# Expert stage of a hybrid decoder step: token rows transposed by VectorE in 32x32 squares, value transposes moved inside the next gate and up products

## What was changed

From the third tile on, the rows of a tile are not transposed by TensorE: VectorE transposes them from where the gather put them straight to `xT`, in 16 instructions of eight 32x32 squares each (32 partitions, 256 elements each). Twelve of them run at the end of the VectorE body two tiles ahead, four at the start of the next body, behind the copy of the transposed value. The first two tiles go through TensorE as before. The value's two transposes on TensorE move from behind a tile's gate and up products to the middle of the next tile's. The row gathers are issued one body earlier. The copy of the second half of the second slice's down weights moves from VectorE to ScalarE.

```diff
+        def x_ready(s):
+
+            return 2 * min(s + 1, 2) + 16 * max(s - 1, 0)
...
             def rows_in(s):
                 if s >= 2:
                     g.wait_ge(who_in[s % 2], 16 * (s // 2))
-                    g.wait_ge(xT_ps, s - 1)
+                    g.wait_ge(xT_sb, x_ready(s - 2))
...
             def body(s):
-                if s > 0:
-                    rows_in(s + 1)
                 if s + 2 <= MOST:
-                    list_in(s + 2)
+                    rows_in(s + 2)
+                if s + 3 <= MOST:
+                    list_in(s + 3)
...
             dve.wait(g, "listed")
+            list_in(2)
             dve.wait(g, "slots")
...
         def down_copy(eng, copy, n, s):
...
-            if s >= 2:
-                eng.wait_ge(dn_ps, s)
+            eng.wait_ge(dn_ps, s)
...
             def transposes(s):
...
                 if s > 0:
-                    t.wait_ge(xT_sb, s)
+                    t.wait_ge(xT_sb, x_ready(s - 1))
...
             def gate_up(s):
...
-                t.wait_ge(xT_sb, s + 1)
+                t.wait_ge(xT_sb, x_ready(s))
...
                 for k in range(KD):
+                    if s > 0 and k == 4:
+                        act_transposes(s - 1)
                     if s > 0 and k % 4 == 0:
                         t.wait_ge(gu_two[k // 4], s)
...
             def body(s):
                 gate_up(s)
                 if s > 0:
-                    act_transposes(s - 1)
-                transposes(s + 1)
-                if s > 0:
                     down(s - 1)
-                elif s == 0:
+                else:
+                    transposes(1)
                     dve.wait(t, "slots")
...
             def tail(s):
                 act_transposes(s)
                 down(s)
-                t.wait_ge(xT_sb, s + 2)
...
         def moe_scalar(a):
...
                 if s > 0:
-                    down_copy(a, copy, 0, s)
+                    for n in range(2):
+                        down_copy(a, copy, n, s)
                     out(s - 1)
...
+            def x_turn(s, quarters):
+
+                if s > MOST:
+                    return
+                p = s % 2
+                v.wait_ge(x_in[p], 16 * (s // 2 + 1))
+                v.wait_ge(gu_ps, s - 1)
+                rows = xin[p].rearrange("n (k b c) -> n b k c", k=KD, b=4)
+                for b in quarters:
+                    for n in range(4):
+                        v.transpose(xT[p][32 * b:32 * b + 32, :, 32 * n:32 * n + 32], rows[32 * n:32 * n + 32, b]).then_inc(xT_sb, 1)
...
                 else:
                     a_copy(s - 1)
+                    x_turn(s + 1, (3,))
                 gate_up_copy(v, v.tensor_copy, 1, s + 1)
-                x_copy(s + 1)
+                if s == 0:
+                    x_copy(1)
                 v.wait_ge(silu_sb, s + 1)
                 if s >= 2:
                     v.wait_ge(aT_ps, s - 1)
                 v.tensor_tensor(hh_[p][:, :], sg[p][:, :], ps[2 + p][:, FE:2 * FE], ALU.mult).then_inc(h_sb, 1)
-                if s > 0:
-                    down_copy(v, v.tensor_copy, 1, s)
+                x_turn(s + 2, (0, 1, 2))
                 if s == 1:
                     split_rows()
```

More of the change, by code:

```diff
@@ L2103, in emit @@
         x_in, y_out = ([sem(f"{n}{p}") for p in range(2)] for n in ("x_in", "y_out"))
-        y_half, xT_half, silu_set = sem("y_half"), sem("xT_half"), sem("silu_set")
+        y_half, silu_set = sem("y_half"), sem("silu_set")
+        def x_ready(s):
+            return 2 * min(s + 1, 2) + 16 * max(s - 1, 0)
         xT_ps, xT_sb, gu_ps, silu_sb, h_sb, aT_ps, aT_sb, dn_ps, y_sb = (sem(n) for n in (
@@ L2190, in tail @@
                             g.indirect_dma_start(ya_far[i][j][half_], None, ys_halves, bass.IndirectOffsetOnAxis(ap=pos_far[:, half_, i, j:j + 1], axis=0)).then_inc(far_in[i], 16)
-                g.wait_ge(x_in[(s + 1) % 2], 16 * ((s + 1) // 2 + 1))
+                for n in (s + 1, s + 2):
+                    if n <= MOST:
+                        g.wait_ge(x_in[n % 2], 16 * (n // 2 + 1))
             g.wait_ge(h2_out, 16 * 9)
@@ L2378, in x_copy @@
                     v.wait_ge(gu_ps, s - 1)
-                v.tensor_copy(xT[p][:, 0:4, :].rearrange("p k n -> p (k n)"), ps[0][:, :]).then_inc(xT_half, 1)
-                v.wait_ge(xT_half, s + 1)
+                v.tensor_copy(xT[p][:, 0:4, :].rearrange("p k n -> p (k n)"), ps[0][:, :]).then_inc(xT_sb, 1)
                 v.tensor_copy(xT[p][:, 4:8, :].rearrange("p k n -> p (k n)"), ps[1][:, :]).then_inc(xT_sb, 1)
+            def x_turn(s, quarters):
[8 more added lines that the diff above has]
+                        v.transpose(xT[p][32 * b:32 * b + 32, :, 32 * n:32 * n + 32], rows[32 * n:32 * n + 32, b]).then_inc(xT_sb, 1)
             def a_copy(s):
```

## The computation

```python
hg = jnp.einsum('td,edf->tef', t, w_gate)      # 1024 -> 256
hu = jnp.einsum('td,edf->tef', t, w_up)        # 1024 -> 256
act = jax.nn.silu(hg) * hu * combine[..., None]
out = jnp.einsum('tef,efd->td', act, w_down)   # 256 -> 1024
```

## Baseline

| what | value |
|---|---|
| time, median of 3 runs | 1124.18 us (1122.35 to 1125.21) |
| the profiled execution's own time, and its span | 1123.22 us, 1121.4 us |
| TensorE busy | 1028.8 us (92%) |
| VectorE busy | 582.7 us (52%) |
| ScalarE busy | 355.5 us (32%) |
| GpSimd busy | 232.2 us (21%) |
| DMA, mean over the span | 158 GB/s |

### One profiled run, no edit

One profiled execution on the slowest core, in us unless ns is written; L12 is line 12 of the kernel. 1 busy time (PEld: TensorE's weight loads), 2 busy tenths in 40 slices (PEclk: granted clock), 3 DMA queues, 4 the chain that ended last, 5 costly groups with the idle time before them and its releaser, 6 DMA issues. The chain is left out here.

```text
span 1121.4 us, 15597 instructions
## 1 busy us (share of the span) xinstructions
PE 1028.8 (92%) x5452; PEld 607.6 (54%) x5452; DVE 582.7 (52%) x1300; ACT 355.5 (32%) x729; POOL 232.2 (21%) x374
## 2 busy tenths in 40 slices
PE   3899999899999889977998999999968999999995
PEld 3466666544587677766887545344433333333342
DVE  3243345777334865567894253456675433323348
ACT  6121221103411264342232433333212433333333
POOL 0100000058342244413111100002232211112350
PEclk9899999989999889797998899999959999999998
DMA  9685626201011420026771920031267767799674
GB/s 332 203 214 195 236 64 235 76 39 76 38 15 30 84 71 1 1 85 238 264 271 25 350 83 20 38 106 65 67 170 273 271 238 245 247 335 361 210 282 162
DMA packets 126997, 177.10 MB, mean 158 GB/s; under 512 B 37471, under 2 KB 81748, under 8 KB 126905
## 3 DMA queue, kind: packets, MB, share of 16 engines
q1 hardware_dynamic: 117510, 147.03, 39.4%
q0 software_dynamic: 6496, 18.96, 5.0%
q10 hardware_dynamic: 2906, 10.02, 2.2%
HBM read 129.06 MB, written 45.85 MB: 156 GB/s over the span
## 5 line engine op out<-in xcount | busy, mean ns | idle before, releaser
L371 PE MATMUL bank<-hw 128*128 128x344 f32 x576 | 170.8, 459 | 3.8 <-ACT hw L555 3.8
L371 PEld LDWEIGHTS bank<-hw 128*128 128x128 f32 x576 | 110.5, 193 | 62.5 <-issue 6.3
L2252 PE MATMUL bank<-hw,H 128*64 (+1 forms) x608 | 136.6, 603 | 2.4 <-DVE H L2381 2.4
L456 PE MATMUL bank<-hw 128*128 128x512 f32 x256 | 115.6, 608 | 4.3 <-ACT qkvT L583 4.3
L2759 PE MATMUL bank<-hw 128*128 128x512 f32 x232 | 106.5, 602 | 0.5 <-DVE hw L1975 0.5
L2252 PEld LDWEIGHTS bank<-hw,H 128*64 128x64 f32 x608 | 44.1, 139 | 90.2 <-issue 90.1
L456 PEld LDWEIGHTS bank<-hw 128*128 128x128 f32 x256 | 64.6, 256 | 51.0 <-issue 32.6
L2364 ACT ACTIVATE hw<-hw 128x2048 f32 x19 | 36.3, 1912 | 112.1 <-PE bank L2252 89.7
L2273 PE MATMUL bank<-yy,H 128*64 (+1 forms) x160 | 69.3, 598 | 2.2 <-ACT H L2343 2.2
L2387 DVE COPY H<-bank 128x256 f32<-128x256 f32 x19 | 8.1, 424 | 110.9 <-PE bank L2233 110.9
L2273 PE MATMUL bank<-V,H 128*64 128x512 f32 x144 | 65.7, 599 | 0.0
(11 more groups left out here) (590 smaller groups left out, 1896.5 us busy)
## 6 DMA issues: line engine op xcount, KB each, us to landing
ys_d<-ZO SPq DMA_DIRECT2D x18, 1024.0 KB, 13.0
yy<-in_w_down SPq DMA_DIRECT2D x16, 1024.0 KB, 11.4
hw<-in_w_gate SPq DMA_DIRECT2D x16, 1024.0 KB, 7.8
hw<-in_w_up SPq DMA_DIRECT2D x16, 1024.0 KB, 11.4
ys_d<-H ACTq DMA_DIRECT2D x19, 512.0 KB, 6.6
hw<-in_w_in SPq DMA_DIRECT2D x4, 2048.0 KB, 8.8
yy<-in_w_ada SPq DMA_DIRECT2D x4, 2048.0 KB, 8.4
hw<-in_w_ada SPq DMA_DIRECT2D x8, 1024.0 KB, 12.0
```

What stands on the lines that cost most here:

```text
L371: mm = t.matmul(ps[3 * (m % 2) + s][:, 0:SEG], w_ring[:, q % 2, k, (m % 4) * P:(m % 4 + 1) * P], hT[:, k, s * SEG:(s + 1) * SEG], start=(k ...
L456: mm = t.matmul(ps[b % 4][0:n, :], tok, w_ring[:, q % 2, k, :], start=(k == 0), stop=(k == KD - 1))
L2252: mm = t.matmul(ps[2 + p][lane, :], xT[p][:, k, lane], wgu[:, bass.ds(bufs[j], 1), k, :].rearrange("p o n -> p (o n)"), start=(k == 0), st ...
```

## Timing with the edit

New time over old: 1.0041, so close to no change.

| what | before | after |
|---|---|---|
| time, median of 17 runs each, side by side | 1122.35 us | 1126.26 us |
| ratio, with its 95% interval | | 1.0041 (1.0027 to 1.0056) |
| profiled execution: span | 1121.4 us | 1127.1 us |
| VectorE busy | 582.7 us (52%) | 676.5 us (60%) |
| TensorE busy | 1028.8 us (92%) | 1024.1 us (91%) |

Here the kernel became 4 us slower; the forecast was 7 us faster. In no comparison did the change bring time.

What follows compares the result with a forecast made beforehand. TensorE was taken to bound the expert stage: 16 savings of 0.87 us give 13.9 us, less 7 us given back (4 start, 2 end, 1 weights), about 7 us faster. Forecast 1117 us, range 1110 to 1124.

Steps and rivals of the forecast that it cites:

- TensorE bounds the steady stretch: Expert stage: TensorE's pieces lie back to back, a tile every 11.69 us; without 0.87 us of row transposes, 10.8.
- 17 savings from the third tile on: Expert stage, taken as 18 tiles: 0.87 us of TensorE row transposes goes from every tile from the third on.
- the price of the transposes: VectorE, each tile: 16 transposes at an estimated 0.41 us, 6.6 us; with copies and product 8.7, under the 10.8 period.
- The rival that VectorE fills the period: Steady tiles: over 0.52 us a transpose VectorE becomes the bound; at 0.7, kernel near 1160 us; any slower outcome got 0.16.
- a 13.89 us wait for weights: Expert stage: wait for an expert's weights, released only by the tile before; it hides one of 17 savings of 0.87 us.
- the 16 forecast: Expert stage: 16 of the 17 savings of 0.87 us count, 13.9 us of gain.
- the start of the stage, put at 4 us: Second tile: row splitting, about 5.5 us of VectorE, stands behind twelve transposes and ahead of the value's copy; 4 us lost.
- the end of the stage, put at 2 us: After the last tile: twelve transposes for rows nobody uses stand ahead of the last value's copy; 2 us lost.
- weights asked for sooner, put at 1 us: Expert stage: faster tiles ask for weights sooner; 1 us of the gain given back.

## Afterwards

### Why the prediction was wrong

The forecast was 7 us faster; measured were 4 us slower in the main comparison (1126.26 against 1122.35 us, ratio 1.0041 with an interval of 1.0027 to 1.0056), and no clear difference on a second chip (1.0013, 0.9990 to 1.0037).

**The main cause.** The steady tiles gained what was forecast, and the ends of the stage cost more than that. VectorE now has 16 transposes per tile in its queue, 12 of them ahead of the copy that the next down product needs, and the traces show that copy only after what stands ahead of it. In the stage's second tile and after its last one TensorE waits for that copy for 4.36 and 5.58 us, and behind each of these waits it ran its products at a granted clock of 0.50 to 0.58. In the profiles of the result, from the broadcast of row numbers ahead of the first tile to the mixing of outputs behind the last, the part from the fourth tile to the last gained 11.4 us and the two ends lost 14.1. With the second tile's row splitting moved out of the way, transposes for absent tiles left out and GpSimd's weight signal put first, and the 32x32 transposes kept, the kernel took 1115.99 us and was faster than the one before, which took 1127.07 us on that chip (ratio 0.9909, 0.9881 to 0.9938); the stage took 234.14 us instead of 243.39. The runs with one part undone, told below, stood beside the same 1127.07 us.

**Right: TensorE bounds the steady stretch, and a tile gets 0.87 us shorter.** The period was 10.82 us after 11.69, where 10.8 was forecast. The stage had 19 tiles, not the 18 that the forecast names; its 17 savings from the third tile on fit 19. An eighteenth went unnoticed: the kernel before also transposed rows behind the last tile, for a tile that this input does not have.

**Right: the price of the transposes.** An estimate of 0.41 us each, from another VectorE instruction over 256 elements, met 0.435 us; that one instruction stands for the other was a guess, and part of the hit is luck. Sixteen took 7.4 us per tile where 6.6 was forecast, and VectorE was busy for 8.9 of 10.82 us in the steady tiles (71.0 us over eight of them). The rival that VectorE fills the period, at over 0.52 us a transpose, did not come.

**Wrong, without weight: a 13.89 us wait for weights, read as TensorE standing still.** It was a piece of the chain of waits, which follows one dependency back. In that time (986.67 to 1000.56 us) TensorE's own timeline shows a whole tile's products (990.88 to 997.9 us), and only 0.80 us of idle ahead of the next ones. One tile more counted as gain than the 16 forecast.

**The step that failed: the start of the stage, put at 4 us.** It cost 9.73 us net up to the fourth tile's products in the profile of the result, and 12.1 and 13.2 us in two more profiled executions with the same code there, each against the one profile of the kernel before. The forecast had the right mechanism, the row splitting behind twelve transposes, and its wait (4.36 us). It left out two things. First, the low clock: the down products behind that wait took 5.18 us (880.64 to 885.82) instead of 3.43, and the first half of the second tile's products 6.43 instead of 3.65, together 4.5 us. Second, GpSimd's order: the second tile's weight signal had moved behind the next gather of rows, so from that tile's row transposes to its products it took 5.88 us instead of 2.69. Its rows landed 0.76 us sooner in that execution, so the products came 2.43 us later. The sum is 4.36 + 4.53 + 2.43 = 11.3 us; less two tiles' savings of 0.87 that is 9.6 of the 9.73. With the row splitting moved into the first tile's idle time the 4.36 us wait and the clock behind it went, 6.3 us in the trace, and the kernel took 1120.69 us. With only the weight signal put first it took 1125.07 us: its wait fell from 4.78 to 1.47 us, but the low clock in the second tile stayed, and the fourth tile came 1.3 us earlier than in one profile of the changed kernel and 3.6 us earlier than in the other.

**Mis-sized: the end of the stage, put at 2 us.** It cost 4.40 us net of the 0.87 us of row transposes that went there. Twelve transposes for rows of tiles that this input does not have took 5.56 us ahead of the last value's copy; TensorE waited 5.58 us where it had waited 2.22, and lost 1.8 us more at a clock of 0.50. Without those transposes the wait was 2.95 us, and the kernel took 1123.73 us. What is left of the wait is ended by ScalarE, which got the second copy of down weights (two copies in 2.00 us, where one took 1.06); no run moved that copy back.

**About right: weights asked for sooner, put at 1 us.** The waits in the last third were 0.71 and 1.58 us, against 0.80 before: 1.5 us more.

**What stays open.** The size of the loss: 0 to 0.5%, from the two comparisons, whose intervals overlap from 1.0027 to 1.0037. The stage alone was 2.7 and 4.9 us longer in the two profiles of the changed kernel; why the second tile's rows landed 3 us later after the broadcast in the second one is not shown. The 2.9 us of span that lie ahead of the stage in the two first traces are not the change's: over seven executions with the same code there, that stretch took from 823.06 to 830.63 us. How much of the second tile's low clock could be avoided was not tried.

### What to carry to other kernels

When work moves from a full engine to one with room, look at what stands behind it in the second engine's queue: the mean load (8.9 of 10.8 us here) says nothing about the copy that another engine waits for, and the first and last rounds, where extra work stands or rounds run that nobody uses, must be laid out one by one. Price a wait of TensorE with the slow products behind it as well: here 4.36 us of waiting cost about 6.1. A long piece of the chain of waits is not idle time until the engine's own timeline shows it idle.

### What the runs showed of the hardware

A VectorE transpose of eight 32x32 squares (32 partitions by 256 elements, f32) took 435 ns, and twelve in a row 5.56 us, 463 ns from one to the next. The granted clock behind a wait of TensorE of nearly the same length was not the same each time: behind 2.95 us of idle it was 0.57 in one run, and behind 2.98 us at the same place 1.00 in another, worth 1.7 us (19.65 against 17.99 us from the last tile's products to the mixing). Over the stretches shown behind the waits of 4.36 to 5.58 us it was 0.50 to 0.58.
